# Token products of a hybrid transformer block: from three split products to plain fp32 on column tiles of TensorE

**Profile.** One profiled execution on the slowest core, in us unless ns is written; L12 is line 12 of the kernel. 1 busy time (PEld: TensorE's weight loads), 2 busy tenths in 40 slices (PEclk: granted clock), 3 DMA queues, 4 the chain that ended last, 5 costly groups with the idle time before them and its releaser, 6 DMA issues.

```text
span 393.7 us, 4626 instructions; the slowest of 8 cores (384.9 to 393.7 us)
## 1 busy us (share of the span) xinstructions
PE 332.3 (84%) x1754; PEld 228.5 (58%) x1754; DVE 282.3 (72%) x427; ACT 223.0 (57%) x300; POOL 87.0 (22%) x22
## 2 busy tenths in 40 slices
PE   0898899933958999999799769999789999999871
PEld 0686788512635866799796365767545555445420
DVE  1676978999999869903245997573668897767654
ACT  3539757660455589331237605575459887666634
POOL 0000007965262334100005980413000000000000
PEclk9999899985979699899989996999889999999997
DMA  7997771855344676090786567299974999999901
GB/s 170 334 333 269 250 233 32 302 201 215 108 166 163 253 270 215 7 313 3 238 296 241 214 211 305 79 325 318 390 295 131 343 308 326 341 342 351 365 3 27
DMA packets 15536, 91.42 MB, mean 232 GB/s; under 512 B 1752, under 2 KB 4184, under 8 KB 5402
## 3 DMA queue, kind: packets, MB, share of 16 engines
q1 hardware_dynamic: 15514, 91.13, 68.0%
HBM read 90.60 MB, written 0.26 MB: 231 GB/s over the span
## 4 chain that ended last, share of the span: by engine, by line
PE 42%; DVE 24%; DMA 15%; ACT 9%; issue 6%; SPq 2%; DVEq 0%; ACTq 0%
PE ps L617 11%; PE ps L618 11%; PE ps L619 11%; DMA raw<-ws 8%; DVE wL L1194 6%; DMA xtok<-xw 5%; ACT wH L940 4%; DVE f L1171 3%; DMA vi<-ws 2%; PE ps L811 2%; DVE mix L1168 2%; PE ps L912 2%; SPq L522 2%; PE ps L758 2%; DVE cv L1175 1%
## 5 line engine op out<-in xcount | busy, mean ns | idle before, releaser
L940 ACT ACTIVATE wH<-raw 128x2048 fp32r<-128x2048 f32 x64 | 121.3, 1910 | 53.4 <-PE ps L619 28.8
L1194 DVE TENSOR_TENSOR wL<-raw,wH 128x2048 fp32r<-128x2048 f32 x50 | 124.4, 2503 | 19.6 <-ACT wH L940 18.9
L598 POOL TENSOR_TENSOR wL<-raw,wH 128x2048 fp32r<-128x2048 f32 x14 | 74.2, 5299 | 181.6 <-ACT wH L940 181.6
L617 PE MATMUL ps<-wH,hH 128*66 128x512 f32 (+3 forms) x104 | 41.1, 395 | 1.5 <-POOL wL L598 1.5
L618 PE MATMUL ps<-wH,hL 128*66 128x512 f32 (+3 forms) x104 | 39.8, 383 | 0.0
L619 PE MATMUL ps<-wL,hH 128*66 128x512 f32 (+3 forms) x104 | 39.4, 379 | 0.0
L617 PE MATMUL ps<-wH,x2H 128*66 128x512 f32 x88 | 36.1, 411 | 2.5 <-DVE wL L1194 1.5
L619 PE MATMUL ps<-wL,x2H 128*66 128x512 f32 x88 | 35.3, 401 | 0.0
L618 PE MATMUL ps<-wH,x2L 128*66 128x512 f32 x88 | 35.2, 400 | 0.0
L617 PE MATMUL ps<-hH,wH 128*128 128x512 f32 x48 | 21.0, 437 | 11.9 <-DVE wL L1168 11.3
L1175 DVE SCALAR_TENSOR_TENSOR cv<-ps,par,cv 128x64 f32<-128x64 f32 x88 | 18.9, 278 | 13.7 <-ACT cv L924 13.2
(11 more groups left out here) (274 smaller groups left out, 643.9 us busy)
## 6 DMA issues: line engine op xcount, KB each, us to landing
raw<-ws SPq DMA_DIRECT2D x75, 1024.0 KB, 8.8
xT<-xT SPq DMA_DIRECT2D x4, 512.0 KB, 10.4
xtok<-xw SPq DMA_DIRECT2D x1, 2048.0 KB, 18.3
vr<-ws SPq DMA_DIRECT2D x2, 1024.0 KB, 9.3
vi<-ws SPq DMA_DIRECT2D x2, 1024.0 KB, 7.8
raw<-ws SPq DMA_DIRECT2D x2, 512.0 KB, 8.9
memT<-memT SPq DMA_DIRECT2D x1, 1024.0 KB, 8.7
decay<-decay SPq DMA_DIRECT2D x1, 528.0 KB, 9.5
```

What stands on the lines that cost most here:

```text
L598: pool.tensor_tensor(wL[PLACE[m][0]][:, :], raw[RAW[m][0]][:, :], wH[PLACE[m][0]][:, :].bitcast(F32), ALU.subtract).then_inc(lo_pool, 1)
L617: pe.matmul(o, aH, bH, start=first, stop=False)
L940: q.sig(act.activation(wH[PLACE[m][0]][:, :], raw[RAW[m][0]][:, :], ACT.Copy), hi_ready)
L1194: q.sig(dve.tensor_tensor(wL[PLACE[m][0]][:, :], raw[RAW[m][0]][:, :], wH[PLACE[m][0]][:, :].bitcast(F32), ALU.subtract), lo_dve)
```

**Old kernel.**

| what | value |
|---|---|
| time, median of 3 runs | 397.09 us (395.77 to 399.17) |
| the profiled execution: time, and span of its slowest core | 395.51 us, 393.7 us |
| spans of the 8 cores | 384.9 to 393.7 us |
| PE busy (weight loads apart) | 332.3 us, 84% |
| DVE busy | 282.3 us, 72% |
| ACT busy | 223.0 us, 57% |
| POOL busy | 87.0 us, 22% |
| high copies of the weight slots, ACT, 64 | 121.3 us, 1910 ns each |
| low parts of the weight slots, DVE, 50 | 124.4 us, 2503 ns each |
| low parts of the weight slots, POOL, 14 | 74.2 us, 5299 ns each |
| HBM read | 90.60 MB |
| DMA queue 1 | 68.0% of 16 engines' span |
| chain that ended last | PE 42%, DVE 24%, DMA 15%, ACT 9%, issue 6% |

**Computes.**

```python
def hybrid_mixer(h, w_in, sinks, lb, hg_norm_g, w_branch, w_out, cos, sin):
    parts = jnp.split(h @ w_in, np.cumsum(IN_SIZES)[:-1].tolist(), axis=-1)
    rq, rk, rv, rg, sq, sk, sv, hq, hf, hi, ho, gates = parts
    y_a = retention(rq, rk, rv, rg, cos, sin)          # reshapes left out
    y_b = swa_with_sinks(sq, sk, sv, sinks, cos, sin)
    y_c = hgrn2(hq, hf, hi, ho, lb, hg_norm_g)
    ys = jnp.stack([y_a, y_b, y_c], axis=2)
    yb = jnp.einsum('bsnc,ncd->bsnd', ys, w_branch)
    g = jax.nn.sigmoid(gates.reshape(B, S, N_BRANCH, D_MODEL))
    return jnp.sum(g * yb, axis=2) @ w_out

def conv_ffn(h, w_up, conv_w, conv_b, w_down):
    z = h @ w_up
    zp = jnp.pad(z, ((0, 0), (CONV_W - 1, 0), (0, 0)))
    zc = conv_b
    for j in range(CONV_W):                            # CONV_W = 3
        zc = zc + zp[:, j:j + S] * conv_w[j]
    a, u = jnp.split(zc, 2, axis=-1)
    return (jax.nn.silu(a) * u) @ w_down

def reference(...):                                    # DEPTH = 1, D_MODEL = 1024, D_FF = 2816
    x = x + hybrid_mixer(rms_norm(x, norm_mix_g), ...)
    x = x + mem_xattn(rms_norm(x, norm_mem_g), rms_norm(mem, mem_norm_g), w_mq, w_mkv, w_mo)
    x = x + conv_ffn(rms_norm(x, norm_ffn_g), w_up, conv_w, conv_b, w_down)
    return rms_norm(x, final_norm_g)
```

**Modification.** All token products except that of rq (66 tokens as stationary operand) are made in plain fp32 from the raw slot, as those of w_down are. The own 64 tokens are multiplied with the two halves of the 512 weight columns on two column tiles of 64; the first 32 rows of the window, which hold the 2 near tokens, with the four quarters on four column tiles of 32. The result of a product is then 128 rows x (256 own + 128 near) in PSUM. What follows is adapted to that layout: scales per row come from small products that pick and fold rows (`sel`, `folded`), transposes from `turned`, and sums of squares in two parts. Only nine slots are still split (rk, hf0, hf1, skv, rq and those of memory keys and values), their low parts by VectorE alone. There are 8 raw buffers instead of 4 (12 from the memory attention on), and 2 pairs of split buffers instead of 4 or 5. GpSimd keeps only a few small copies.

```diff
-RAWS = 4
+RAWS = 8
-WR = 4
-FIFTH_AT = "u1a"
-POOL_LO = {m for m in range(M_OF["hqb"], len(SPLIT))
-           if (m % 4 == 1 if M_OF["g5a"] <= m < M_OF["u0a"] else m % 2 == 0)} 
-POOL_LO = {m for m in POOL_LO if m < M_OF["u0a"]}
-WHOLE = {M_OF[f"dn{i}"] for i in range(CH)}
+WR = 2
+SPLITTED = {M_OF[n] for n in ("rk", "hf0", "hf1", "skv", "rq", "mk0", "mk1", "mva", "mvb")}
+WHOLE = set(range(len(SPLIT))) - SPLITTED
+OB = 256
+QB = 128
+BW = OB + QB
+QT = 32
...
-            def tokens(slots, name, xh, xl, first=0, tiles_in_all=None, width=512, halves_of=None):
+            def tokens(slots, name, xh, xl=None, first=0, tiles_in_all=None, width=512, halves_of=None, xf=None):
                 for i, slot in enumerate(slots):
-                    ready(slot)
+                    whole = M_OF[slot] in WHOLE
+                    if whole:
+                        pe.wait_ge(*landed(M_OF[slot]))
+                    else:
+                        ready(slot)
...
+                    if whole:
+                        v = raw[RAW[M_OF[slot]][0]][:, :].rearrange("p (k c) -> p k c", c=width)
+                        for k in range(tiles):
+                            kk = first + i * tiles + k
+                            for s in range(2):
+                                own = ps[OWN * s:OWN * s + OWN, G[name].bank, 0:OB]
+                                pe.matmul(own, xf[:, kk, HALO:T], v[:, k, OB * s:OB * s + OB], start=kk == 0,
+                                          stop=kk == n - 1, skip_group_check=True)
+                            for j in range(4):
+                                near = ps[QT * j:QT * j + QT, G[name].bank, OB:BW]
+                                last = pe.matmul(near, xf[:, kk, 0:QT], v[:, k, QB * j:QB * j + QB], start=False,
+                                                 stop=kk == n - 1, skip_group_check=True)
+                        last.then_inc(split_used, 1)
+                        continue
...
+            def turned(name, src):
+                claim(name)
+                o = bank(name, P, 0, HT).rearrange("p (a t) -> p a t", a=4)
+                for c in range(2):
+                    pe.matmul(o[:, c:c + 3:2, HALO:T], src[:, P * c:P * c + P],
+                              ident.rearrange("p (a t) -> p a t", a=2), start=True, stop=True)
+                end(pe.matmul(o[:, :, 0:HALO], src[:, OB:BW], ident.rearrange("p (a t) -> p a t", a=4)[:, :, 0:HALO],
+                              start=True, stop=True), name)
+            def folded(name, src):
+                pe.wait_ge(EV["picks"], 7)
+                claim(name)
+                pe.matmul(bank(name, P, 0, 1), fold_own[:, :], src[:, 0:1], start=True, stop=True)
+                end(pe.matmul(bank(name, P, 1, 2), fold_near[:, :], src[:, 1:2], start=True, stop=True), name)
...
+            pe.wait_ge(EV["h_own"], 1)
-            tokens(["hqa", "hqb"], "hq", hH, hL)
-            tokens(["sqa", "sqb"], "sq", hH, hL)
+            tokens(["hqa", "hqb"], "hq", None, xf=h_own)
+            tokens(["sqa", "sqb"], "sq", None, xf=h_own)
...
-                    tokens([f"u{c}a"], f"u{c}", x2H, x2L, 0, KD, halves_of=halves_of)
+                    tokens([f"u{c}a"], f"u{c}", None, None, 0, KD, halves_of=halves_of, xf=x2T)
...
+            def scaled(name, dst, fn, by):
+                hi(ROOM[name])
+                act.wait_ge(*made(name))
+                for i, (a, b) in enumerate(((0, OB), (OB, BW))):
+                    do(dst[:, a:b], bank(name, P, a, b), fn, name if i else None, scale=by[:, i:i + 1])
...
-                    do(z[c % 2][:, :], bank(f"u{c}", T), ACT.Copy, f"u{c}", scale=small[0:T, 75:76])
+                    scaled(f"u{c}", z[c % 2], ACT.Copy, sumB[:, 22:24])
...
+            dve.wait_ge(*made("sel"))
+            copy(selB[:, :], bank("sel", P, 0, 2 + 4 * QT), "sel")
+            lo(ROOM["skv1"])
+            dve.wait_ge(*made("skv1"))
+            tt(h_own, hH[:, :, 0:T].bitcast(F32), hL[:, :, 0:T].bitcast(F32), ALU.add, "h_own")
```

More of the change, by code:

```diff
@@ L213 @@
 G = place_groups()
[L216 to L241, removed]
 def raw_places():
@@ L276, with far, slots_by @@
 PLACE = split_places()
+def far(u):
+    m = u
+    while m + 1 < len(SPLIT):
+        old = [b for b in (RAW[m + 1][1], PLACE[m + 1][1]) if b is not None]
+        if old and max(old) > u:
+            break
+        m += 1
+    return m
+NEXT = {"yr": "wb20", "yh": "wb21", "msum": "mva", "mk2": "mva", "mk3": "mva", "mq": "mva", "fold_1": "mva", "fold_2": "u1b", "mxT0": "wo0b", "mxT1": "wo0b", "wo0": "mqa", "wo1": "mqa", "x1T0": "mqa", "x1T1": "mqa",
+        "mqT": "mva", "ms0": "mvb", "ms1": "mvb", "mp0": "mo1", "mp1": "mo1", "mo": "mo1", "wm0": "u0a", "wm1": "u0b",
+        "x2T0": "u0b",
+        "x2T1": "u0b"}
+def slots_by():
+    out, m = {}, -1
+    for name, _, slot in psum_groups():
+        if name in ("mvA", "mvB"):
+            slot = "mvb"
+        elif slot is not None:
+            m = M_OF[slot]
+        out[name] = far(m) if slot is None else far(M_OF[slot] - 1)
+        if name[:2] in ("zr", "zh") or name in ("g5", "so", "g4"):
+            out[name] = min(out[name], M_OF["wb00"])
+        if name in NEXT:
+            out[name] = min(out[name], M_OF[NEXT[name]])
+    return out
+ROOM = slots_by()
 K_ID = 0
@@ L431, in build @@
         late = {}
[L432 to L436, removed]
+        for name, shape in (("mxT", [P, KD, T]), ("x1T", [P, KD, T]), ("x2", [P, 2, BW]), ("x2T", [P, KD, T]),
+                            ("mq", [P, BW]), ("mqT", [P, 4, T]), ("moT", [P, 4, T]), ("mPT", [P, 8, T])):
+            late[name] = at(name, o, shape)
             o += int(np.prod(shape[1:])) * 4
         assert o <= U + 24 * KIB
-        mxH, mxL, x1H, x1L, x2, x2H, x2L, mq, mqT, moH, moL, mPT = late.values()
+        mxT, x1T, x2, x2T, mq, mqT, moT, mPT = late.values()
         mP = at("mP", AX, [T, 4, M])
@@ L442, in build @@
                 for i, o in enumerate((HX + 16 * KIB, GX + 4 * KIB, XTOK, XTOK + 8 * KIB))]
-        wH.append(at("wH4", AX, [P, SLOT], F32R))
-        wL.append(at("wL4", U, [P, SLOT], F32R))
         o = HX + 4 * KF * 2 * OWN
-        z = [at(f"z{i}", o + 2048 * i, [T, 512]) for i in range(2)]
-        squares = at("squares", o, [T, D])
+        z = [at(f"z{i}", o + 2048 * i, [P, BW]) for i in range(2)]
+        squares, squares3 = at("squares", o, [P, 2, BW]), at("squares3", o, [OWN, D])
         assert o + 4096 <= HX + 16 * KIB
@@ L493, in lo_of @@
         def lo_of(m):
-            mine = [i for i in range(m + 1) if i not in WHOLE and (i in POOL_LO) == (m in POOL_LO)]
-            return (lo_pool if m in POOL_LO else lo_dve), len(mine)
+            return lo_dve, len([i for i in range(m + 1) if i not in WHOLE])
         def made(name):
@@ L574, in _ @@
                     sp.wait_ge(*read("wm1"))
-                    load(x2own[:, :], x2[HALO:T, :], "x2_own")
+                    for i in range(2):
+                        load(x2own[:, :].rearrange("p (e i c) -> p e i c", e=2, i=2)[:, :, i, :],
+                             x2[OWN * i:OWN * i + OWN, :, 0:OB], "x2_own")
                     load(gfin[:, :], gfin_in.to_broadcast([OWN, D]), "gfin_in")
@@ L585, in _, with blocks, every @@
         def _(pool):
[L586 to L599, removed]
+            def blocks(x, n):
+                return x[:, :].rearrange("p (a t) -> p a t", a=n)
+            def every(x, n):
+                return x.unsqueeze(1).to_broadcast([P, n, P // n])
+            pool.wait_ge(EV["cst_in"], 16)
+            pool.tensor_copy(blocks(pick_own, 2), every(ident[:, HALO:T], 2)).then_inc(EV["picks"], 1)
+            pool.tensor_copy(blocks(pick_near, 4), every(ident[:, 0:QT], 4)).then_inc(EV["picks"], 1)
+            pool.tensor_tensor(blocks(fold_own, 2), every(ident[:, 0:OWN], 2), every(ident[:, OWN:P], 2),
+                               ALU.add).then_inc(EV["picks"], 1)
+            pool.wait_ge(*made("sc3"))
+            pool.tensor_copy(blocks(fold_near, 4), every(ident[:, 0:QT], 4)).then_inc(EV["picks"], 1)
+            for j in range(1, 4):
+                pool.wait_ge(EV["picks"], 3 + j)
+                pool.tensor_tensor(blocks(fold_near, 4), blocks(fold_near, 4), every(ident[:, QT * j:QT * j + QT], 4),
+                                   ALU.add).then_inc(EV["picks"], 1)
         @block.tensor
@@ L696, in _ @@
                 end(pe.matmul(bank(name), cst[:, K_PERM:K_PERM + P], rkc[:, e, :], start=True, stop=True), name)
+            pe.wait_ge(EV["csr"], 1)
+            claim("sel")
+            pe.wait_ge(EV["picks"], 2)
+            for s, pick in enumerate((pick_own, pick_near)):
+                pe.matmul(bank("sel", P, s, s + 1), pick[:, :], rstd[:, 0, 0:1], start=True, stop=True)
+                for c in range(2):
+                    o = 2 + QT * (2 * s + c)
+                    last = pe.matmul(bank("sel", P, o, o + QT), pick[:, :], csr[c][:, 0, :], start=True, stop=True)
+            end(last, "sel")
```

(168 more changed lines are left out.)

248 lines of the change are left out of this document (92 added, 156 removed).

**After the run.** Run time went up by 9.7%.

The changed kernel takes 435.75 us (median of 4, 435.23 to 436.82) against 397.4 us (median of 4, 395.77 to 399.17): 1.0967 of the time before, 95% interval 1.0915 to 1.102, slower. The forecast was slower, 412 us, range 370 to 434.

The account below looks back on a forecast made before the run. TensorE was taken as the engine with least slack, except VectorE in the first projections. 397 us plus 61 for width changes minus 45 given back made 413 us; predicted 412 us, range 370 to 434.

Parts of the forecast that it names:

- Streaming brings no gain: In token products, own about 0.47 us plus near about 0.23 make 0.7 us per k-tile, what is spent today.
- 0.14 us for a change of shape: Own to near and back makes two changes per k-tile: about 0.97 us, or 0.27 x 224 = +61 us of TensorE.
- 45 us given back by the splits and waits that go: Most slots lose their splits and waits, eight raw buffers let loads run ahead; TensorE idled 62 us, 45 come back.
- In the first projections about nine splits leave VectorE: VectorE, busy 78.5 of 84 us there, loses about nine splits from its chain; within the 45 us, not sized separately.
- Hand-offs between branches, w_out and memory get shorter: Hand-offs among branches, wo, mq and wm get shorter; within the 45 us given back, not sized separately.
- Up products: The up products hold 88 of the 224 k-tiles, each priced 0.27 us more; TensorE was busy 70 of 75 us there.
- If widths can change without a drain the kernel ends at 368 us: Other side: token k-tiles stay at 0.7 us, recovered waits are the whole effect, 368 us; faster by over 1% given 0.38.

**Why the forecast got the direction and the k-tile right and the time wrong.**

The change replaced three split products by plain fp32 on column tiles of 64 and of 32, in turn for each k-tile (a step of 128 in the contraction, with its 512 weight columns; four of them share a loaded slot of weights, and 224 of them are concerned). "Own" are the products of the core's 64 tokens, "near" those of the 32 rows with the 2 tokens before them. The forecast was 412 us in a range of 370 to 434; the kernel took 435.75 us, from 397.4.

The main cause of the loss is the alternation of the tile width. A k-tile went from 0.69 to 0.94 us: its columns cost 0.43 us (own) and 0.21 us (near), and each of its two changes between 64 and 32 wide tiles adds 0.15 us, in 224 k-tiles 67 us of TensorE. With the products of a slot only reordered, own before near, so that the width changes twice in a slot and not twice in each of its four k-tiles, the slot fell from 3.76 to 2.89 us and the kernel to 391.87 us, 0.980 of the time of the kernel before (0.9748 to 0.9854). With all token products on 32 wide tiles, which takes more instructions and leaves no change of width inside them, a k-tile took 0.65 us and the kernel, in a single execution, 383.2 us, where the kernel before took 399.96. The Trainium skill, TensorEngine Tiling (Array Packing), Tiling Modes, states that a change of the tiling mode drains TensorE while a change of tile does not. These runs agree as far as the price goes, about 0.15 us for each change of width at a granted clock of 1.00 and none where the width stays; they do not show what TensorE does in that time.

Step by step:

- *Streaming brings no gain: 0.7 us by columns against 0.69.* Close: without width changes a k-tile takes 0.65 us, and four 32 wide tiles do run abreast. The forecast read 0.47 us for the own part off the down product, whose 1.87 us for four products contain a change of width of their own; the columns alone are 0.43 and 0.21 us.
- *0.14 us for a change of shape, read off the value product of the window attention, whose products alternate between 128 and 64 rows and take 0.26 us for 66 columns; so 0.97 us for a k-tile and +61 us of TensorE.* Nearly right: a change costs 0.15 us and the k-tile 0.94 us, with 0.06 us too much for the columns and 0.03 us too little for the two changes. PE's busy time rose by 395.5 - 332.3 = 63.2 us, but that is partly luck: at full clock the k-tiles are 224 x 0.25 = 56 us, and the rest lies in products that the forecast had not counted, and in the clock. The turns of the new layout take 0.64 + 0.12 us in the up stage where they took 0.46, so 3.3 us for 11 chunks. The value products are busy 2.0 us more; their first half, at a clock of 1.00, takes 7.0 us as before (6.9), and their second half had a clock of 0.69 instead of 0.81, so these 2 us go with the clock rather than with their tile widths.
- *45 us given back by the splits and waits that go.* This step failed: it was 23 us. The forecast took the whole idle time of PE, 393.7 - 332.3 = 61.4 us, as the pot, and gave back three quarters. But 10.1 us of it is the tail, and 14.3 us (62.5 - 48.2) lie ahead of the first token product, where the slots are still split; neither was touched. That leaves 37 us that could be had at all. By stages the idle time fell from 33.8 to 15.3 us up to the first value product, from 11.8 to 9.9 from the branches to the memory attention, and from 3.1 to 0 in the up products. The sum with the right sizes is 397 + 63 - 23 = 437 us.
- *In the first projections about nine splits leave VectorE.* In that stretch (41 to 125 us) VectorE made nine low parts before and makes two after, so about seven left. It was enough to remove the waits there. The forecast did not mention that the clock would follow: from 65 us to the value product of the window attention it was granted 0.84 before and 0.94 after, which shortens busy time there by an amount that no run separated.
- *Hand-offs between branches, w_out and memory get shorter.* They did, but a new wait took their place: PE's idle time fell by 1.9 us only. Before, the waits of TensorE in that stretch (in total us, times, longest) were led by

```profile
PE ps L670 <- DVE mix L1168: 3.8, 2, 3.1
PE ps L617 <- issue: 1.9, 1, 1.9
PE ps L882 <- DVE mv L1178: 1.1, 1, 1.1
```

and after the change, in the same stretch, by

```profile
PE ps L633 <- DVE wL L1240: 6.9, 2, 4.7
PE ps L953 <- DVE mv L1224: 1.1, 1, 1.1
PE ps L683 <- ACT yaT L998: 1.0, 1, 1.0
```

  L633 is the first of the three products of a slot that is still split. The low parts of the memory value slots now come 6.9 us late. Which of the reordered work around them does it, the fewer split buffers or VectorE's new order, was not tried.
- *Up products: 88 of the 224 k-tiles, so 24 us more by the forecast's 0.27 each.* Right in size: 22.4 us more busy, 3.1 us of idle used up, 19.3 us longer.
- *If widths can change without a drain the kernel ends at 368 us.* The premise was wrong, and even with no change of width inside the token products the one execution took 383.2 us. That kernel keeps the width changes of the value products and of the down products, and the new wait; its up products took 86.6 us, where they had taken 85.4 before the change.

In short, VectorE and ScalarE were relieved of 245 us of work, and most of it did not pace the kernel. Mainly up to the first value product, where VectorE was busy 78.5 of 84 us in one stretch, did their relief pay: 18.5 us less idle, about what TensorE's extra work there cost (19.2 us). It is these waits of TensorE, in the stretch from 65 to 153 us of the kernel before, that went:

```profile
PE ps L670 <- DVE sqr L1168: 11.6, 1, 11.6
PE ps L745 <- DVE both L1175: 4.7, 1, 4.7
PE ps L758 <- DVE sP L1175: 1.9, 1, 1.9
PE ps L617 <- POOL wL L598: 1.5, 2, 0.8
```

After the change the same stretch shows one of 1.4 us.

With 4 raw buffers instead of the 8 of the change the kernel took 445.36 us, about 7 us slower by the ratios, so the deeper buffers helped a little and are not a cause of the loss.

**What to carry to other kernels.**

When products go on column tiles, count the changes of tile width in the instruction order and price each by a row of the trace where the shape alternates; group products of one width, or use one width for all, before judging the idea. The price of a change that is read off such a row has to be kept out of the price of the columns, or it is counted twice. When work is taken from helper engines, read the gain stage by stage from the idle time of the pacing engine, leave out the start and the tail, and expect nothing in stages where that engine does not wait.

**What the runs showed of the hardware that I had not expected.**

- Plain fp32 on four 32 wide column tiles reaches four abreast: 128 columns on each in 0.22 us, and 256 columns in 0.43 us, while two 64 wide tiles pass 512 columns each in 2 x 0.43 us, which is the same rate for each tile. The records of such small products, each with its own load of 32 columns, pass at 32 ns apiece, so the 12 or 16 records of a k-tile did not limit it.
- At a granted clock of 0.50 (124.05 to 129.00 us of the changed kernel, the lower level of 1.2 GHz) the own part of a k-tile took 1.05 us and the near part 0.59. The first row is a window with its length, PE's busy time, granted clock, DMA share and GB/s:

```profile
124.05:129.00 4.95, 4.95 (x39) 0.50 0.00 0
...
124.05 1.05 PE ps L683 x4
125.10 0.59 PE ps L687 x8
```

  Twice the columns' 0.43 and 0.21 us leaves 0.19 and 0.17 us. The price of a width change hardly grew while the columns doubled, an observation of this one stretch that no experiment followed up.
